# GpSimd makes the queries' sine products, and the first pair of heads is scored before the last query block

**Profile.** The page is one execution under the profiler, slowest core; times in us unless marked ns, Lnnn a source line. Parts: engine busy times, 40 slices in busy tenths (PEclk is TensorE's granted clock), DMA queues, the critical chain, the costliest instruction groups (busy, mean ns, idle before and its releaser), DMA issues.

```text
span 1256.4 us, 25340 instructions
## 1 busy us (share of the span) xinstructions
PE 1239.4 (99%) x8630; PEld 1125.5 (90%) x8630; DVE 882.7 (70%) x1550; ACT 768.8 (61%) x1487; POOL 455.2 (36%) x413
## 2 busy tenths in 40 slices
PE   8999999999999999999999899999999999999998
PEld 8988888888988988888889699999999889888887
DVE  5687877876576677778779885555447776877654
ACT  6566777765555587776566864444446776655433
POOL 2011477731000167761144037760001330688100
PEclk9999999999999999999999999999999999999999
DMA  7642566667665456567555055555556443665665
GB/s 263 188 138 77 183 197 186 185 216 212 214 184 160 136 185 192 187 187 227 176 168 154 34 156 181 173 183 180 172 165 195 153 133 110 184 193 184 208 191 154
DMA packets 65904, 218.65 MB, mean 174 GB/s; under 512 B 9168, under 2 KB 13472, under 8 KB 65696
## 3 DMA queue, kind: packets, MB, share of 16 engines
q1 hardware_dynamic: 63488, 210.99, 54.6%
q10 hardware_dynamic: 2336, 6.58, 1.6%
HBM read 214.04 MB, written 1.08 MB: 171 GB/s over the span
## 4 chain that ended last, share of the span: by engine, by line
PE 73%; DVE 8%; issue 7%; POOL 6%; ACT 3%; DMA 1%; POOLq 0%; SPq 0%; ACTq 0%; DVEq 0%
PE bank L377 19%; PE bank L361 12%; PE bank L363 11%; PE bank L362 11%; PE bank L378 10%; POOL scratch L660 3%; DVE wlo L345 3%; DVE uhi_ulo L443 1%; POOL ahi_alo L664 1%; POOL scratch L662 1%; PE bank L1034 1%; PE bank L1019 1%; PE bank L1312 1%; DVE scratch L652 1%; ACT ahi_alo L611 1%
## 5 line engine op out<-in xcount | busy, mean ns | idle before, releaser
L345 DVE TENSOR_TENSOR wlo<-raw,whi 128x1024 fp32r<-128x1024 f32 x390 | 502.8, 1301 | 156.3 <-ACT whi L340 154.9
L340 ACT ACTIVATE whi<-raw 128x1024 fp32r<-128x1024 f32 x390 | 406.6, 1047 | 176.6 <-PE bank L378 92.8
L377 PE MATMUL bank<-uhi_ulo,whi 128*128 128x512 f32 x960 | 336.5, 394 | 0.7 <-DVE uhi_ulo L443 0.6
L378 PE MATMUL bank<-uhi_ulo,wlo 128*128 128x256 f32 x960 | 269.2, 280 | 0.0
L361 PE MATMUL bank<-uhi_ulo,whi 128*128 128x272 f32 (+1 forms) x808 | 238.0, 295 | 2.3 <-DVE wlo L345 2.2
L363 PE MATMUL bank<-uhi_ulo,wlo 128*128 128x272 f32 (+1 forms) x808 | 231.2, 286 | 0.0
L362 PE MATMUL bank<-uhi_ulo,whi 128*128 128x272 f32 (+1 forms) x808 | 230.3, 285 | 0.0
L377 PEld LDWEIGHTS bank<-uhi_ulo,whi 128*128 128x128 f32 x960 | 180.2, 188 | 42.5 <-DVE uhi_ulo L443 1.7
L377 PE MATMUL bank<-ahi_alo,whi 128*128 128x512 f32 x608 | 212.4, 393 | 0.0
L378 PEld LDWEIGHTS bank<-uhi_ulo,wlo 128*128 128x128 f32 x960 | 180.4, 188 | 0.1
L378 PE MATMUL bank<-ahi_alo,wlo 128*128 128x256 f32 x608 | 170.5, 280 | 0.0
(11 more groups left out here) (321 smaller groups left out, 1847.8 us busy)
## 6 DMA issues: line engine op xcount, KB each, us to landing
raw<-stream SPq DMA_DIRECT2D x390, 512.0 KB, 4.0
scratch<-decay ACTq DMA_DIRECT2D x8, 416.0 KB, 3.8
scratch<-relh ACTq DMA_DIRECT2D x8, 384.0 KB, 3.5
scratch<-scratch SPq DMA_DIRECT2D x60, 34.0 KB, 2.6
constants<-consts SPq DMA_DIRECT2D x1, 1300.0 KB, 10.6
h<-xT SPq DMA_DIRECT2D x4, 256.0 KB, 4.6
out<-h SPq DMA_DIRECT2D x8, 128.0 KB, 4.0
raw<-stream SPq DMA_DIRECT2D x2, 256.0 KB, 4.8
```

The lines of the kernel that those rows point to most:

```text
L340: act.activation(whi[:, s, 0:w], raw[:, s, 0:w], ACT.Copy).then_inc(w_hi, 1)
L345: dve.tensor_tensor(wlo[:, s, 0:w], raw[:, s, 0:w], whi[:, s, 0:w].bitcast(F32), ALU.subtract).then_inc(w_lo, 1)
L377: pe.matmul(dst, hi, both[:, :, c0 + i, FIRST], start=first and i == 0, stop=end, skip_group_check=True)
L378: mm = pe.matmul(dst[:, 0:SEQ], lo, both[:, 0, c0 + i, FIRST], start=False, stop=end, skip_group_check=True)
```

**Timings so far.**

| what | value |
|---|---|
| median of three runs | 1258.68 us (1258.16 to 1260.28) |
| the profiled execution | 1258.15 us, span 1256.4 us |
| busy: TensorE, VectorE, ScalarE, GpSimd | 1239.4, 882.7, 768.8, 455.2 us |
| 660 to 690 us (30 us, query units): TensorE, VectorE busy | 30.0, 28.6 us |
| 690 to 720 us (30 us, pairs of heads): TensorE, VectorE, ScalarE busy | 25.8, 27.5, 26.8 us |
| granted TensorE clock, 690 to 695 and 695 to 700 us | 0.92 and 0.74 of full |

**Reference program.**

```python
q, k, v, qi, ki, wi = jnp.split(h @ w_in, list(A_SPLITS), axis=-1)
q = rope(rms_norm_2(q.reshape(B, T, A_Q_HEADS, HEAD_DIM), q_gain), cos, sin)
k = rope(rms_norm_2(k.reshape(B, T, A_KV_HEADS, HEAD_DIM), k_gain), cos, sin)
...
qi = rope(qi.reshape(B, T, IDX_HEADS, IDX_DIM), cos, sin)
ki = rope(ki[:, :, None, :], cos, sin)[:, :, 0, :]
...
logits = jnp.einsum('qhd,sd->qhs', qi_blk, ki_s)
score = jnp.einsum('qh,qhs->qs', w_blk, jax.nn.relu(logits))
score = jnp.where(causal, score, -jnp.inf)
_, idx = lax.top_k(score, topk)          # topk = 64
...
s = jnp.einsum('qgrd,qkgd->qgrk', q_blk, k_sel) * scale
p = jax.nn.softmax(jnp.where(valid[:, None, None, :], s, -jnp.inf), axis=-1)
return jnp.einsum('qgrk,qkgd->qgrd', p, v_sel)
```

**Change tried.** The scores of the first pair are issued on TensorE before the last unit, not after it, and that pair's exponentials on ScalarE before the last unit's copy and square. The 20 top-k steps fall in the iterations 8 to 15 and no longer in 16. GpSimd makes the sine products of the eight query blocks in front of its additions; VectorE keeps those of the keys and the index. On VectorE the first pair's scaling stands before the second pair's maxima, and the last two negated scales stand before the third pair's maxima.

```diff
@@ dsa_pe
             for i in range(len(DSA)):
-                unit(i, inside=(lambda: index(0)) if i == 5 else None)
                 if i == len(DSA) - 1:
                     scores(0)
+                unit(i, inside=(lambda: index(0)) if i == 5 else None)
@@ dsa_act
                 split_hi(act, At(n0 + i + AHEAD))
+                if i == len(DSA) - 1:
+                    pair_biased_exp_act(act, dsa, 0)
                 if DSA[i][0] in ("qi", "dq"):
                     query(i)
...
             a = dsa
-            pair_biased_exp_act(act, a, 0)
             rms(len(DSA) - 2)
             rms(len(DSA) - 1)
@@ dsa_dve
-                dve.tensor_tensor(dsa_rope(i), yr[:, o % 4, :], sing if DSA[i][0] == "dq" else const("sin"), ALU.mult).then_inc(y_sin, 1)
+                dve.tensor_tensor(dsa_rope(i), yr[:, o % 4, :], const("sin"), ALU.mult).then_inc(y_sin, 1)
 
             def second(i):
-                if rope_of(i) is not None:
-                    rotated(i)
                 if DSA[i][0] == "dq":
                     negated(i)
+                elif rope_of(i) is not None:
+                    rotated(i)
...
-                for n in range(2 * TOPK_STEPS * (i - 8) // 9, 2 * TOPK_STEPS * (i - 7) // 9):
-                    if n >= 0:
+                if 8 <= i < 16:
+                    for n in range(2 * TOPK_STEPS * (i - 8) // 8, 2 * TOPK_STEPS * (i - 7) // 8):
                         topk_step(dve, link, n // TOPK_STEPS, n % TOPK_STEPS)
...
             for s in range(10):
+                if s == 1:
+                    joint_scale_dve(dve, link, a, 0)
                 if s == 2:
+                    second(len(DSA) - 2)
+                    second(len(DSA) - 1)
                     dve.wait_ge(y_sin, ROPED["dq"] + 8)
...
-                if 1 <= s <= 8:
+                if 2 <= s <= 8:
                     joint_scale_dve(dve, link, a, s - 1)
                 if s == 1:
-                    second(len(DSA) - 2)
-                    second(len(DSA) - 1)
                     tail_max_dve(dve, link, 0)
@@ dsa_pool
             def add(o):
+                dst = dsa_rope(units[o])
+                if DSA[units[o]][0] == "dq":
+                    swapped(pool, o)
+                    pool.tensor_tensor(dst, yr[:, o % 4, :], sing, ALU.mult).then_inc(y_sin, 1)
                 pool.wait_ge(y_sin, o + 1)
                 pool.wait_ge(y_cos, o + 1)
-                dst = dsa_rope(units[o])
```

**Outcome.** New time over old: 1.0044, so close to no change.

The changed kernel took 1263.74 us (median of six runs, 1263.32 to 1263.82) beside 1258.16 us for the kernel before (median of six; the three of them that were known ahead of the prediction had 1258.68): 1.0044 times the time before, 95% interval 1.0033 to 1.0055. It is 5.6 us slower; 1.7 us less was forecast (1257.0), and the range (1255.4 to 1258.8) does not hold it.

What follows compares the result with a forecast made beforehand. TensorE bounds the stage to the last query block, then a VectorE-ScalarE-TensorE handover. Mask 2.6 us earlier, third pair's exponentials 1.9 us earlier, less 0.2 to 0.5 us for TensorE's wait: 1257.0 us, 1.7 us less, range 1255.4 to 1258.8.

Steps and rivals of the forecast that it cites:

- the sum: Last query block: mask near 686.2, first exponentials near 687.0, square about 689.5, third pair's exponentials 694.6, 1.9 us earlier.
- Six sine products of 0.44 us go from the stretch ahead of the mask: VectorE before the top-k mask: six sine products fewer end the mask 2.6 us earlier, near 686.2 instead of 688.84.
- GpSimd has room: GpSimd in the query blocks: three products of some 0.8 us fit in a block of 3.7 us.
- Behind the square ScalarE takes the 5.1 us that it took before: ScalarE after the last block's square, about 689.5: 5.1 us without a wait to the third pair's exponentials at 694.6.
- TensorE's wait for the square costs 0.2 to 0.5 us: TensorE before the last block's statistics and second pair's scores: waiting for the later square takes 0.2 to 0.5 us off the gain.
- The strongest way to a slower time: TensorE's clock drops over the scores, VectorE awaits GpSimd's last sine product: some 3 us against 1.9; slower 0.06.
- Spreading the top-k steps over eight blocks removes no work: VectorE's top-k steps: spreading them over eight blocks saves no work, only keeps them out of the last iteration.

**Why the prediction was wrong.**

The kernel became 5.6 us slower (1263.74 against 1258.16 us), and two causes were shown, each by a run of its own. What failed in the prediction is both: the mask was not early but late, and the wait that the new order puts on TensorE was priced at 0.2 to 0.5 us where the new orders cost 4.0. The third pair's exponentials, which the sum has at 694.6 us, started at 701.8; 3.6 of these 7.2 us are the mask (689.8 instead of 686.2), the rest lies behind it.

**The main cause: the first pair's exponentials stand on ScalarE ahead of the last query block's copy and square.** TensorE's next work in program order after the last unit is that block's statistics, which need the square; the second pair's scores and all that follows are queued behind and started at 694.33 us instead of 688.91. ScalarE sat idle 4.75 us for the first maxima, though from about 687.6 us on it could have made the copy and the square (there the copy starts in the run in which it stands first), and TensorE idled 5.19 us. With the sine products put back on VectorE, so that only the new orders were left, the kernel still took 1262.14 us: 4.0 of the 5.6 us. With ScalarE's order alone taken back, TensorE's wait shrank to 0.47 us and 2.8 us came back.

**Most of the price of that wait is the clock.** TensorE had no work from 688.05 to 693.24 us; its granted clock was 1.00 up to 690 and 0.50 (1.2 GHz) from 690 to 700 us, and from the start of the statistics, over the scores and the first transposes, to the fourth pair's scores it took 7.4 us. When matmuls that nobody reads filled 4.8 us of the wait, the clock stayed at 1.00, the same matmuls took 4.3 us, and the kernel took 1260.81 us: 2.9 us less with more work.

**The second cause: the moved products don't free VectorE, they hold it up.** On the kernel before, the sine products moved to GpSimd and nothing else changed, the time rose by 2.0 us to 1260.13 us (1.0015, 1.0006 to 1.0024), and the mask ended 1.5 us later. 4.0 us (interval 2.6 to 6.0) and 2.0 us (0.8 to 3.0) make 6.0; both together cost 5.6, so the sum agrees within these intervals and shows no more than that.

Point by point, with what the prediction said:

- *Six sine products of 0.44 us go from the stretch ahead of the mask, so the mask ends 2.6 us earlier, near 686.2 us.* This step failed first. It ended 0.9 us later, at 689.74 (1.0 us, at 689.81, with the traces shifted so that the stage starts at the same time; later times called shifted are meant so). The sum took instructions of VectorE away as if the others kept their length. But low parts went from 1.22 to as much as 1.76 us and the negated scales from 0.16 to as much as 0.73 us where they met a product of GpSimd. From start to start on VectorE's timeline, from the low part at 658.3 us to the mask, the account closes: the six products are 2.1 us less (0.35 us each, since the next instruction starts before they end), the low parts 1.15 us more in sum, the negated scales 1.5 and one step of the mask 0.5, which makes 1.0 us more. Even with no sine product on either engine, the mask came only 0.5 us earlier than before. The sine product on VectorE had done a second job: GpSimd's sum waited for it, and it stood behind the low part, so GpSimd's products fell into the top-k steps. When waits were added that put GpSimd there again, and the sine products left out, the mask ended 1.9 us earlier than before.

  The Trainium skill says on the page "SBUF — State Buffer", section "Who interferes with whom", that the pair of ports which VectorE shares with GpSimd is an exclusive lock: an instruction of VectorE with two inputs in SBUF contends with one of GpSimd that reads SBUF, one in a mode that uses both ports contends too, and whoever issues first has the pair for the whole instruction. The trace agrees: the low part (two inputs) started inside a product of GpSimd and took 1.76 instead of 1.22 us, the next product of GpSimd started inside the low part and took 1.75 instead of 0.77, and the top-k maxima (one input) took their 0.43 us beside GpSimd. The Trainium skill's page "Perfetto Trace Analysis", section "Optimizing Scalar/DVE Operations", says outright that moving work between those two might not help; the move alone cost 2.0 us here.

- *GpSimd has room: three products of some 0.8 us in a block of 3.7 us.* By its busy time it has. But only the top-k steps kept their length beside it, and they last some 2 us in a block of two steps (about 1.0 us each) and 3 us where the change puts three; three products of 0.77 us are 2.3 us and don't fit into two steps. Whether they could be placed without a collision where there are three was not run.

- *Behind the square ScalarE takes the 5.1 us that it took before, without a wait.* This failed even where the mask was early. In the run without sine products and with waits that put GpSimd into the top-k steps, the square ended 0.8 us later than the sum had it (690.3 shifted, against 689.5), but from there, at 692.1 in that trace, to the third pair's exponentials at 700.59 it was 8.5 us: ScalarE waited 1.18 us for the second pair's maxima and 1.71 us for the first transposes, because TensorE reached the second pair's scores only behind the statistics and made them, and the transposes, at a granted clock of 0.50 (693 to 699 us). The 5.1 us were read where TensorE had done the statistics and two pairs' scores by the time the exponentials began; the change removes that lead.

- *TensorE's wait for the square costs 0.2 to 0.5 us.* It measured 5.19 us, 4.00 with the sine products on VectorE and 2.31 with the earliest mask, plus what the clock took. Even with everything else right it had to be longer than priced: TensorE's work ahead of the wait ended at 688.05 us, and the sum has the square ready at 689.5.

- *The strongest way to a slower time: TensorE waits for the square, drops its clock, and VectorE waits for the last sine product; 1260.0 us, and a chance of 0.06 for slower by over 0.2%.* The first half of the mechanism named here is the main one. Its price, some 3 us, was too small, and it was set against a gain of 1.9 us that was not there. VectorE did not wait for the last sine product: that ended at 697.29 us, before VectorE got there at 698.90. The 0.75 us that it idled in front of the third pair's maxima passed while TensorE made that pair's scores (to 699.52).

- *Spreading the top-k steps over eight blocks removes no work.* Nothing speaks against it: 16 steps stand between the low part at 658.3 us and the mask in both kernels, in the same time. With the sine products back on VectorE the mask ended 0.5 us earlier than before; one product less stands ahead of it there, and the collisions fall elsewhere (the low parts 0.5 us longer in sum, a step of the mask 0.6 us shorter).

What stays open: with ScalarE's order taken back the kernel is still 2.8 us slower by the medians (1.0008 to 1.0026), and with the products alone 2.0 us (1.0006 to 1.0024). These intervals overlap almost wholly, and in both traces the third pair's exponentials start at 698.04 us shifted, so a further cost of the other new orders is not shown. The scaling of the first pair, which now stands ahead of the second pair's maxima and waited 1.25 us for the exponentials there, was not run by itself. Nor is it shown how much of the 2.0 us of the products is VectorE's lateness (the mask's is 1.5 us) and how much the clock's (granted 0.56 from 695 to 700 us in that trace, 0.74 in the kernel before).

**What to carry to other kernels.**

Before an instruction is moved ahead of another in an in-order queue, look at who waits for the one that is pushed back: here 0.8 us of copy and square that had stood in idle time became the thing that the fullest engine waited for, and a bound that ends late (the mask) was put in front of work that was ready. Price an idle stretch of TensorE with the clock that the trace shows behind it, not by its length alone. And when work goes from VectorE to GpSimd, take the sum not from busy times but from what runs beside what: a dependency that makes GpSimd wait can be what keeps the two apart, and taking it away has a price.

**What the runs showed of the hardware.**

Matmuls that nobody reads made the kernel faster by 2.9 us: 4.8 us of them kept the granted clock at 1.00 instead of 0.50. An instruction as small as 128 x 4 numbers on VectorE took 0.73 us instead of 0.16 beside a product of GpSimd, and ended at 671.32 us with it (671.30): what was lost there is the rest of the other's instruction, not a share of one's own. And waits added to GpSimd alone, in the kernel without the sine products, let VectorE end its mask 1.4 us earlier.
